# Hybrid attention and state-space encoder: subtracting and limiting the decay exponents in 24 column blocks

**Profiler page.** One profiled execution on the slowest core, in us unless ns is written; L12 is line 12 of the kernel. 1 busy time (PEld: TensorE's weight loads), 2 busy tenths in 40 slices (PEclk: granted clock), 3 DMA queues, 4 the chain that ended last, 5 costly groups with the idle time before them and its releaser, 6 DMA issues.

```text
span 2474.7 us, 36521 instructions
## 1 busy us (share of the span) xinstructions
PE 2446.4 (99%) x13908; PEld 2321.5 (94%) x13908; DVE 1596.2 (65%) x2310; ACT 919.4 (37%) x1519; POOL 0.2 (0%) x4
## 2 busy tenths in 40 slices
PE   7999999999999999999999999999999999999998
PEld 6999999999999999999999999999999888888887
DVE  5676755555555555554888878887888655544447
ACT  6333433333333333333544454455445321211122
POOL 0000000000000000000000000000000000000000
PEclk9999999999999999999999999999999999999999
DMA  4235333333333333337454644554554322222224
GB/s 160 78 113 181 89 104 97 100 93 93 95 102 100 101 102 100 100 93 237 143 154 137 218 142 153 176 179 142 179 157 136 124 94 94 94 78 109 94 91 182
DMA packets 288162, 310.16 MB, mean 125 GB/s; under 512 B 12902, under 2 KB 230182, under 8 KB 285143
## 3 DMA queue, kind: packets, MB, share of 16 engines
q1 hardware_dynamic: 254887, 203.18, 26.6%
q10 hardware_dynamic: 33200, 106.02, 12.9%
HBM read 255.12 MB, written 61.37 MB: 128 GB/s over the span
## 4 chain that ended last, share of the span: by engine, by line
PE 96%; DMA 1%; DVE 1%; ACT 1%; ACTq 0%; issue 0%; SPq 0%; DVEq 0%
PE ps L881 36%; PE ps L679 21%; PE ps L954 20%; PE ps L657 7%; PE ps L840 2%; PE ps L807 2%; PE ps L774 2%; PE ps L790 1%; PE ps L850 1%; DMA w_raw<-in_w_in 1%; PE ps L612 0%; PE ps L814 0%; PE ps L693 0%; PE ps L781 0%; PE ps L823 0%; PE ps L863 0%
## 5 line engine op out<-in xcount | busy, mean ns | idle before, releaser
L881 PE MATMUL ps<-h_hi,w_hi 128*128 128x384 f32 x960 | 322.2, 336 | 0.0
L881 PE MATMUL ps<-h_lo,w_hi 128*128 128x384 f32 x960 | 322.0, 335 | 0.0
L881 PE MATMUL ps<-h_hi,w_lo 128*128 128x384 f32 x960 | 321.7, 335 | 0.0
L1921 DVE TENSOR_TENSOR w_lo<-raw_qk,w_hi 128x512 fp32r<-128x512 f32 x240 | 165.7, 691 | 201.2 <-ACT w_hi L1331 200.2
L954 PE MATMUL ps<-h_hi 128*128 128x512 f32 x756 | 293.9, 389 | 0.0
L954 PE MATMUL ps<-h_lo,h_hi 128*128 128x512 f32 x756 | 293.3, 388 | 0.0
L954 PE MATMUL ps<-h_hi,h_lo 128*128 128x512 f32 x756 | 293.2, 388 | 0.0
L679 PE MATMUL ps<-h_hi,w_hi 128*128 128x384 f32 x1056 | 275.0, 341 | 0.0
L679 PE MATMUL ps<-h_lo,w_hi 128*128 128x384 f32 x1056 | 268.9, 335 | 0.0
L679 PE MATMUL ps<-h_hi,w_lo 128*128 128x384 f32 x1056 | 268.9, 335 | 0.0
L1038 ACT ACTIVATE w_hi<-w_raw 128x512 fp32r<-128x512 f32 x176 | 110.0, 628 | 399.0 <-PE ps L679 270.6
(11 more groups left out here) (267 smaller groups left out, 4216.1 us busy)
## 6 DMA issues: line engine op xcount, KB each, us to landing
raw_qk<-in_w_in SPq DMA_DIRECT2D x90, 512.0 KB, 3.9
w_raw<-in_w_in SPq DMA_DIRECT2D x176, 256.0 KB, 3.9
stage<-in_w_out SPq DMA_DIRECT2D x31, 1024.0 KB, 5.0
stage<-loc_scr ACTq DMA_DIRECT2D x16, 1536.0 KB, 7.1
stage<-zx_scr ACTq DMA_DIRECT2D x46, 384.0 KB, 8.9
stage<-in_w_in SPq DMA_DIRECT2D x30, 512.0 KB, 4.0
u_scr<-stage ACTq DMA_DIRECT2D x32, 384.0 KB, 2.6
zx_scr<-w_raw SPq DMA_DIRECT2D x30, 384.0 KB, 2.3
```

What stands on the lines that cost most here:

```text
L881: ins = nc.tensor.matmul(ps[:, bank, 0:HALF_T], w, h(k), start=(start and kk == 0 and q == 0), stop=(last and kk == KC - 1 and q == 2), sk ...
L1921: nc.vector.tensor_tensor(w_lo[:, n_slot(n, pp), :], src, w_hi[:, n_slot(n, pp), :].bitcast(f32), ALU.subtract).then_inc(w_lo_done, 1)
```

**Old kernel.**

| what | value |
|---|---|
| median of 3 runs | 2478.78 us |
| span of the profiled execution | 2474.7 us |
| lowest of the 3 runs | 2477.81 us |
| TensorE busy | 2446.4 us, 99% |
| VectorE busy | 1596.2 us, 65% |
| ScalarE busy | 919.4 us, 37% |
| share of TensorE in the chain that ended last | 96% |

**Computes.**

```python
def ssd_scan(x, dt, a, bmat, cmat):
    ...
    a_cs = jnp.cumsum(adt, axis=2)
    seg = a_cs[:, :, :, None] - a_cs[:, :, None, :]
    decay = jnp.exp(jnp.where(causal, seg, -jnp.inf))
    cb = jnp.einsum("bclgn,bcsgn->bclsg", cc, bc)
    y_diag = jnp.einsum("bclsg,bclsgh,bcsghp->bclghp", cb, decay, xc)
    ...
```

**Modification.** The two passes over the decay tile become 24 operations, one for each block of 128 columns. Each reads two scalars per partition: first the minimum with `loc + 87`, then the subtraction of `loc`, which is the same as the minimum of the difference and 87 but for rounding. `loc + 87` is computed once, in the prologue, into the half of `loc_ssum` that stood unused. The sum of squares that later overwrites `loc_ssum` waits for the last head's exponents.

```diff
-        loc_cols = loc_ssum[:, 0:TT * 64]
+        loc_cols, loc_high = (loc_ssum[:, i * TT * 64:(i + 1) * TT * 64] for i in range(2))
...
                 dve.wait_ge(loc_read, 2)
+                did(nc.vector.tensor_scalar(loc_high, loc_cols, EXP_MAX, None, ALU.add))
                 settle()
...
             def decay_exponents(a):
                 dve.wait_ge(decay_in, 16 * a + 16)
-                dv = decay.rearrange("p (r n) -> p r n", n=P)
-                tt(dv, dv, loc_cols[:, 24 * a:24 * a + 24].unsqueeze(2).broadcast_to([P, 24, P]), ALU.subtract)
-                settle()
-                nc.vector.tensor_scalar(decay, decay, EXP_MAX, None, ALU.min).then_inc(decay_arg, 1)
+                for r in range(24):
+                    block, at = decay[:, r * P:(r + 1) * P], 24 * a + r
+                    last = nc.vector.tensor_scalar(block, block, loc_high[:, at:at + 1], loc_cols[:, at:at + 1],
+                                                   ALU.min, ALU.subtract)
+                last.then_inc(decay_arg, 1)
...
                     decay_exponents(a)
                     if i is None:
                         dve.wait_ge(u_first_in, 16)
+                        dve.wait_ge(decay_arg, HEADS)
                         nc.vector.tensor_tensor(ssum, u_first[0], u_first[0], ALU.mult).then_inc(usq_added, 1)
```

**Predicted.** TensorE was taken to set the time across the sixteen heads, so VectorE counts only through a late hand-over; 2478.8 us plus 1.6 us of stalls gave about 2480 us, range 2475 to 2498.

**Effect.** The edit hardly moved the run time (+0.15%).

The median went from 2478.55 us to 2482.19 us, each over 20 runs: a ratio of 1.0015, 95% interval 1.0008 to 1.0022. So the kernel is slower by 3.6 us, a small difference but one that can be measured; the lowest runs of the two, 2475.50 and 2479.25 us, lie 3.75 us apart. One of the 20 runs before took 4960.64 us, twice the others; the ratio leaves it out, and it hardly moves the median. The profiled execution took 2479.26 us, near the lowest of its 20 runs; its span is 2477.4 us, 2.7 us more than the one of before.

The account below looks back on a forecast made before the run.

Parts of the forecast that it names:

- The limit: In the sixteen heads TensorE is busy for all 746 us, VectorE for 619 us; work saved on VectorE brings nothing.
- The cost on VectorE: Per head, 24 operations at 0.25 us make 6.0 us against 5.05 us taken out, about 1 us more.
- Its two parts: Per 128-column operation on VectorE: about 0.20 us start to start with one pointer, some 60 ns more with two.
- the extra addition at the start: One addition of 384 columns at the start, claimed to be off the path.
- ScalarE's exponential: In the head, it starts at 1235.44 us and was claimed to have more slack than 1.1 us.
- the stall of TensorE: At TensorE's read of pTs_lo: slack of 1.1 us about swallows the extra 1 us; 0.1 us in 16 heads, 1.6 us.
- The way to the other side: Two-pointer pieces cost full 0.34 us, 8.2 us per head; TensorE stands 2.0 us per head; 2511 us, still within 2%.

**Why the prediction was right, and which term was off.**

- **The limit.** The prediction said that TensorE sets the time in the 16 heads, so that no saving on VectorE can shorten it. That holds: with 24 operations that read one scalar, the exponents take 4.70 us per head instead of 5.05 us, and the kernel takes 2478.49 us, ratio 0.9999 (0.9990 to 1.0008).
- **The cost on VectorE.** It said that the 24 operations take about 6.0 us per head, some 1 us more than the two passes. The trace shows 6.15 us against 5.05 us, 1.10 us more. Its two parts, 0.20 us from start to start with one scalar and some 60 ns more for the second, also hold: with one scalar the operations start 0.20 us apart (4.70 us for 24), with two scalars 0.256 us apart, and one operation lasts 280 ns or 338 ns. It put two other things off the path, the extra addition at the start and ScalarE's exponential. That holds too: TensorE comes to its products ahead of the first head no later than before (1153.60 and 1153.63 us), and the exponential starts 1.4 us after the exponents are done. The Trainium skill, in "VectorE: DVE Perf Modes", section "The TRN2 errata — SBUF-src ops pay a fixed extra latency per instruction", says that a large tile pays a certain latency once and many small tiles pay it each. The trace agrees: wide limits took 1760 ns for 3072 columns and 1227 ns for 2048, so 0.52 ns a column; at that rate the 128 columns of one operation are 67 ns, and it lasts 338 ns. The Trainium skill, in "VectorE: DVE Perf Modes", section "The perf-mode tier table (the rule you actually need)", gives 1227 ns for an fp32 `tensor_scalar` of 2048 elements in SBUF, at twice the base rate. The trace agrees: a limit over 2048 columns, put in beside the two wide passes, took 1227 ns on average.
- **The main cause.** The kernel became 3.6 us slower because the exponents grew by 1.10 us, which is all the lead that VectorE had with pTs_lo, the low part of the transposed probabilities behind them. Before, TensorE read pTs_lo about 1.1 us after it was done in the second to the fifteenth head (0.83 us in the first, 0.67 us in the last); now it reads it 0.05 or 0.06 us after it in every head. With half of the 24 operations moved behind pTs_lo in 15 heads, and nothing taken away, the kernel took 2478.74 us, ratio 1.0002 (0.9993 to 1.0012). With the two wide passes of before and one more pass of 1.23 us, so with no short operations at all, it took 2484.09 us, ratio 1.0023 (1.0014 to 1.0032). So the length ahead of pTs_lo counts, and neither the number nor the form of the operations.
- **The term that was mis-sized.** The prediction put the stall of TensorE at 0.1 us in each of 16 heads, 1.6 us in all, against a measured 3.6 us. Its own numbers, 0.95 us added against 1.10 us of slack, give no stall at all, so the 0.1 us was an allowance and not a result. That it had the right sign, and that the total came within 2.2 us of the measured one, is in part luck. It took the distance of 1.10 us for slack that can be used to its end. But a hand-over on which TensorE waits costs something of itself: L814, the first product that reads pTs_lo, starts 0.06 us after it, and its first matmul holds up the next by 0.22 us instead of 0.12 us. So 0.17 us per head were lost though 1.10 us had been added to a distance of 1.10 us; about 0.93 us was usable. With the two wide passes and one more, 1.26 us was added and 0.35 us lost, which gives 0.91 us. The last head, which the prediction treated like the others, had only 0.67 us, and there 1.29 us was added, as the sum of squares must now wait for the last exponent; it lost 0.78 us. Between the L814 of the first head and that of the last this makes 3.2 us. Where the other 0.4 us of the 3.6 us arise was not followed; what the first head itself loses lies ahead of that stretch.
- **The way to the other side.** As the strongest way to a longer time the prediction named pieces that do not overlap at all, 8.2 us per head and 2511 us. They overlap, 338 ns long and 256 ns apart. But the rule behind it, that time past the slack comes out one for one at the end, holds: eight more operations per head, 2.17 us, lengthened a head by 2.18 us, and the kernel took 2521.63 us (about 3 us of it came with a lower granted clock in two heads, and up to 4.6 us were lost ahead of the first head's added work).

**What to carry to other kernels.**

Before cutting a wide pass into pieces with a scalar each, price one piece by its fixed time: here 24 pieces of 128 columns with two scalars cost 6.15 us, more than the 5.05 us of a full-width subtraction and a limit, and with one scalar and a constant 4.70 us. An engine off the critical path still has a deadline: find the first result behind the change that the limiting engine reads, and take its lead there as the budget, less the hand-over (about 0.2 us here), in each repetition and in the last one, whose order may differ. If the budget is short, work whose own reader comes later can be moved behind that result.

**What the runs showed that was not expected.**

- A scalar read per partition has a price of its own in short operations: 280 ns for 128 columns with one and a constant, 338 ns with two. The two forms also differ in the order of minimum and subtraction. That the scalar makes the difference is supported by other operations of the kernel before: 350 ns for 256 columns with one scalar and 677 ns for 772 columns with two come, at 0.52 ns a column, to 283 and 342 ns for 128 columns.
- A short wait of TensorE costs more than its length: after pTs_lo came just in time, the first matmul held up its follower by 0.10 us more (0.22 instead of 0.12 us), and by as much after most waits of 2 us, though the profile of the kernel after shows TensorE as busy for all but 0.67 of 746 us.
- With eight more operations per head TensorE waited about 2 us in each head, and sometimes the clock fell with it: in 2 of 16 heads the granted clock fell to 1.2 GHz behind the wait (0.57 on average over 4 us in one of them), the first matmul took 0.58 us instead of 0.38 us, and the head lost another 1.5 us. In the other 14 heads the same wait did not lengthen the head in this way.
- The entry into the first head differs between executions by up to 2.5 us (its L814 starts between 1185.30 and 1187.84 us in the five profiled executions without the eight added operations), nearly as much as the whole effect of the change; the distance from the first head to the last is the better measure in a trace. A good part of the difference is the clock, more than a thousand microseconds earlier. In the two latest of the five the granted clock was 0.62 from 92 to 96 us, although TensorE had been busy all the time from 45 us on, and TensorE came to the products of L863, ahead of the first head, at 1154.92 and 1155.18 us; in the other three the clock was 1.00 there and L863 started between 1153.23 and 1153.63 us. What made it fall was not followed. The windows of the kernel after, of the one with half of the operations moved, and of the one with eight more (busy us of PE, PEld, DVE, ACT and POOL, then the granted clock and DMA):

```profile
92.00:96.00 4.00, 4.00 (x25) 4.00 (x25) 2.42 (x14) 1.90 (x2) 0.00 (x0) 1.00 0.11 24
92.00:96.00 4.00, 4.00 (x16) 4.00 (x15) 2.47 (x14) 1.87 (x2) 0.00 (x0) 0.62 0.13 29
92.00:96.00 4.00, 4.00 (x15) 4.00 (x16) 1.99 (x14) 1.88 (x2) 0.00 (x0) 0.50 0.11 24
```
